# Input in four transfers, squares and sums by quarters, and unread products in TensorE's pauses

### What does this kernel compute?

```python
def rms_norm(x, g):
    xf = x.astype(jnp.float32)
    y = xf * lax.rsqrt(jnp.mean(xf * xf, axis=-1, keepdims=True) + EPS)
    return (y * g.astype(jnp.float32)).astype(x.dtype)

hn = rms_norm(h, g_mix_pre[i])                 # first place
proj = hn @ w_in[i]
...
h = h + rms_norm(merged @ w_out[i], g_mix_post[i])
hn = rms_norm(h, g_ffn_pre[i])                 # second place
f_gate, f_up = jnp.split(hn @ w_ffn_in[i], 2, axis=-1)
...
second_block(...)                              # retention, attention, experts
```

### What does the change do?

x is sent in four transfers of two tiles each, the first and third on the queue of SyncE, the second and fourth on that of ScalarE, ahead of its other loads. ScalarE squares each quarter as it lands, and TensorE sums each quarter when it is squared. Before and after the sums at both places TensorE computes ten products of the matrix of ones with itself, 128 x 128 x 128, into a bank that nobody reads at that time; they wait for no other engine's data than the ones.

```diff
-        x_loaded, cols_loaded, rows_loaded = sem("x_loaded"), sem("cols_loaded"), sem("rows_loaded")
+        x_loaded = [sem(f"x_loaded{i}") for i in range(4)]
+        cols_loaded, rows_loaded = sem("cols_loaded"), sem("rows_loaded")
...
         def _(sp):
-            sp.dma_start(X0[:, :, :], x_cm).then_inc(x_loaded, 16)
+            for j in (0, 2):
+                sp.dma_start(X0[:, 2 * j:2 * j + 2, :], x_cm[:, 2 * j:2 * j + 2, :]).then_inc(x_loaded[j], 16)
...
+            def idle_products(count):
+
+                for _ in range(count):
+                    nc.tensor.matmul(AUX[0][:, 0:P], ONES[:, :], ONES[:, :], start=True, stop=True)
+
             pe.wait_ge(ones_ready, 1)
-            square_sums()
+            idle_products(10)
+            square_sums(per=2)
+            idle_products(10)
...
             pairs_and_sums(MERGED, KT, SC, True)
+            idle_products(10)
             square_sums(per=2)
+            idle_products(10)
             loop(pairs, 5, X1, KT, 8, need_half)
...
+            for j in (1, 3):
+                act.dma_start(X0[:, 2 * j:2 * j + 2, :], x_cm[:, 2 * j:2 * j + 2, :]).then_inc(x_loaded[j], 16)
             act.dma_start(CO[:, :], cols).then_inc(cols_loaded, 16)
...
-            act.wait_ge(x_loaded, 16)
-            nc.scalar.activation(SC[:, :, :], X0[:, :, :], ACT.Square).then_inc(squares_ready, 1)
+            for j in range(4):
+                act.wait_ge(x_loaded[j], 16)
+                nc.scalar.activation(SC[:, 2 * j:2 * j + 2, :], X0[:, 2 * j:2 * j + 2, :], ACT.Square)\
+                  .then_inc(squares_ready, 1)
             root(RS)
...
             dve.wait_ge(cols_loaded, 16)
-            dve.wait_ge(x_loaded, 16)
+            for j in range(4):
+                dve.wait_ge(x_loaded[j], 16)
             rstd(0, D, EPS)
```

### What does the profiler show before the change?

How to read it: one execution, slowest core, us unless ns; L and a number is a source line. 1 busy time by engine, 2 the same in 40 slices (tenths; PEclk the granted TensorE clock), 3 DMA queues, 4 the chain that set the end, 5 groups by cost and what they waited for, 6 DMA issues and landing times.

```text
span 2412.2 us, 23228 instructions
## 1 busy us (share of the span) xinstructions
PE 2151.3 (89%) x7018; PEld 1290.0 (53%) x7018; DVE 1195.4 (50%) x2866; ACT 684.4 (28%) x1486; POOL 596.7 (25%) x545
## 2 busy tenths in 40 slices
PE   7989998999999999999988787789989998878786
PEld 6858887888885755444433222238644443322222
DVE  2982112000141034666666666643366666666675
ACT  1001201000110122334343434432343444343442
POOL 0210000000000001443434444420044444544442
PEclk9999998999999999999999999999999999999999
DMA  5434342444354325999999999973199999999997
GB/s 213 145 121 148 140 140 102 145 154 152 127 211 157 138 106 193 421 422 421 421 422 421 422 422 422 422 290 140 68 422 422 422 421 421 421 422 422 422 422 328
DMA packets 97558, 702.52 MB, mean 291 GB/s; under 512 B 10960, under 2 KB 11216, under 8 KB 12240
## 3 DMA queue, kind: packets, MB, share of 16 engines
q0 software_dynamic: 73728, 536.90, 53.5%
q1 hardware_dynamic: 21024, 149.96, 17.4%
q10 hardware_dynamic: 2736, 14.74, 1.6%
HBM read 700.51 MB, written 1.05 MB: 291 GB/s over the span
## 4 chain that ended last, share of the span: by engine, by line
PE 47%; DMA 36%; issue 7%; DVE 5%; ACT 4%; DVEq 1%; POOL 0%; POOLq 0%; PEld 0%
DMA arena<-uv,expert_index 36%; PE acc L417 27%; PE aux L752 9%; PE aux L606 3%; PE acc L445 3%; DVE arena L1362 2%; PE acc L674 1%; ACT arena L1171 1%; ACT arena L1174 1%; PE aux L487 1%; DVE arena L1670 1%; PE acc L762 0%; ACT L1171 0%; ACT L1163 0%; DVEq L107 0%
## 5 line engine op out<-in xcount | busy, mean ns | idle before, releaser
L752 PE MATMUL aux<-arena 128*128 128x512 f32 x2048 | 1011.6, 622 | 198.8 <-ACT arena L1174 192.9
L1670 DVE SCALAR_TENSOR_TENSOR arena<-arena 128x1024 f32<-128x1024 f32 x512 | 634.7, 1240 | 447.4 <-DMA arena<-uv,expert_index 446.8
L949 POOL DMA_INDIRECT arena<-uv,expert_index x512 | 571.1, 1115 | 1129.3 <-PE aux L752 655.6
L752 PEld LDWEIGHTS aux<-arena 128*128 128x128 f32 x2048 | 364.3, 192 | 750.2 <-ACT arena L1174 465.8
L417 PE MATMUL acc<-x,w_ring 128*128 128x256 f32 x2352 | 518.4, 384 | 14.5 <-DVE x L1326 9.2
L417 PEld LDWEIGHTS acc<-x,w_ring 128*128 128x128 f32 x2352 | 452.5, 193 | 79.5 <-issue 8.1
L1171 ACT ACTIVATE arena<-ident,dots 128x128 f32<-128x128 f32 x512 | 205.3, 401 | 721.2 <-DVE arena L1670 719.6
L417 PE MATMUL acc<-arena,w_ring 128*128 128x256 f32 x1032 | 224.9, 379 | 3.7 <-DVE arena L1422 1.6
L417 PEld LDWEIGHTS acc<-arena,w_ring 128*128 128x128 f32 x1032 | 195.7, 190 | 31.7 <-issue 2.6
L1174 ACT ACTIVATE arena<-arena,gate 128x128 f32<-128x128 f32 x512 | 205.5, 401 | 17.0
L936 POOL IOTA arena<- 128x512 int32 x1 | 0.6, 558 | 556.4 <-DVEq L1474 556.4
(11 more groups left out here) (219 smaller groups left out, 1169.2 us busy)
## 6 DMA issues: line engine op xcount, KB each, us to landing
w_ring<-stream SPq DMA_DIRECT2D x141, 1024.0 KB, 4.8
arena<-uv,expert_index POOLq DMA_INDIRECT x512, 14.9
row_vectors<-rows ACTq DMA_DIRECT2D x4, 1024.0 KB, 10.4
first_query_weights<-first_heads ACTq DMA_DIRECT2D x4, 1024.0 KB, 15.6
scratch<-keys ACTq DMA_DIRECT2D x2, 1024.0 KB, 6.1
x<-first_heads ACTq DMA_DIRECT2D x2, 1024.0 KB, 4.7
x<-x_cm SPq DMA_DIRECT2D x1, 1024.0 KB, 5.7
out<-arena SPq DMA_DIRECT2D x4, 256.0 KB, 4.6
```

The costliest lines, as they stand in the source:

```text
L752: last = nc.tensor.matmul(AUX[2 * tt + c][:, :], DG[:, slot, :], G[:, slot, D + c * 512:D + (c + 1) * 512], start=False, stop=closes)
L949: pool.indirect_dma_start(G[:, s % RING, :], None, uv, bass.IndirectOffsetOnAxis(ap=EIDX[:, par, s:s + 1], axis=0),).then_inc(gathered[s % ...
L1670: v.scalar_tensor_tensor(G[:, slot, 0:D], G[:, slot, 0:D], 1.0, HTM[:, tt, :], ALU.mult, ALU.mult, accum_out=HD[:, slot:slot + 1]).then_in ...
```

### What were the times without the change?

| what | value |
|---|---|
| time, median of 3 runs | 2413.22 us (2413.04 to 2415.74) |
| profiled execution | 2414.29 us, span 2412.2 us |
| TensorE products (PE) | 2151.3 us busy, 89% of the span |
| TensorE weight loads (PEld) | 1290.0 us busy, 53% |
| VectorE | 1195.4 us busy, 50% |
| ScalarE | 684.4 us busy, 28% |
| mean granted clock of TensorE | 0.983 |
| transfer of x, 1024 KB | 5.7 us to landing |

### What was expected?

TensorE was taken to bound the kernel where the change acts. Gains of 3.7 at the first sums, 1.0 behind them and 1.3 at the second site made 6.0 us together, giving 2407.2 us, range 2403.0 to 2411.5.

### Did it help?

Run time stayed within half a per cent, down by 0.33%.

The changed kernel takes 2405.28 us (median of 8 runs, 2404.8 to 2406.58); the kernel before, measured beside it, takes 2413.23 (2411.48 to 2415.74). The ratio is 0.9967, 95% interval 0.9956 to 0.9978: 7.95 us less, where 6.0 were forecast. The profiled executions took 2414.29 and 2404.86 us, with spans of 2412.2 and 2403.0, so the two traces lie 9.2 us apart.

What follows compares the result with a forecast made beforehand.

Steps and rivals of the forecast that it cites:

- Input and squares: At the kernel's beginning: squares by quarters let the first sums start near 6.7 us, about 1.8 earlier, despite a later table load.
- Warming ahead of the sums: First normalisation: ten unread products delay nothing and may warm TensorE; sums end at 11 (10.2 warm, 13 cold), gaining 3.7 us.
- Ten products behind the first sums: Pause of 4.4 us behind the first sums: products fill 2.2, leave 2.2 idle; half of some 2.0 counted, 1.0 us.
- Second place: Second site, with the same two pauses: half of 2.0 and a little in the sums give 1.3 us.
- What the beginning gains moves everything behind it forward: Whole kernel behind the beginning: products follow without a pause, so an early gain shifts all later work; no size of its own.
- The way to the other side: Strongest counter-case: clocks fall as before, quarters land later behind weights, slow unread products hold up the sums; time 2414.5 us.

### Why was the prediction right in direction, and wrong in two of its steps?

The main cause of the 7.95 us is TensorE's path through two normalisations: its sums start earlier, and it works at its higher clock for more of the time around them. In the two traces, which lie 9.2 us apart, 4.8 come at the first normalisation and 2.6 at the second; 3.2 more come at two later pauses that the change does not touch, and 1.4 are lost in the sums of the convolution. By the medians, each beside its own kernel before, the early start by quarters gives 3.06 us; with ten unread products ahead of the first sums it is 4.27; with ten more behind those sums it is 4.22, so no gain of these shows; the intervals of these three overlap, and it is the traces that show the ten ahead, with a first product of the projections at 14.76 instead of 16.54 us. The kernel with the twenty at the second place as well has the remaining 3.7.

- **Input and squares: right.** The sums were forecast to start near 6.7 us; they started at 6.76. The limit was named too: ScalarE's table load, put off by two more issues, ended at 6.07, and the first square followed at 6.08. That is why four transfers matter little: with x in one transfer and all else as changed, the first product of the projections started 0.14 us later. The page "ScalarE: Activation LUTs" of the Trainium skill, section "What ACT_TABLE_LOAD costs", gives about 1283 ns for such a load; the trace agrees, with 1.28 us.
- **Warming ahead of the sums: right, and a little undersized.** The ten products ran from 1.07 to 5.31 us at low speed and delayed nothing. The sixteen records of sums then took 3.72 us, to 10.5, where the forecast hedged between 10.2 and 13 and took 11. The first product came 4.24 us earlier instead of 3.7. Without the ten products the sums began at 0.42 us a record and took 5.33. The page "TensorE: Matmul & The Clock Gate" of the Trainium skill, section "What's actually happening", says that the clock is set by how busy the engine has been recently, with 1.2 GHz for an idle one; these two durations agree.
- **Ten products behind the first sums: wrong.** They were counted as half of what a lasting clock would be worth, 1.0 us; the kernel took 2409.57 us with them and 2409.52 without them. They shorten TensorE's rest from 4.56 to 2.33 us, and the clock fell behind the 2.33 all the same: the mean clock from 14 to 20 us was 0.72 with and without them, and the first pair of tiles took 8.9 us both times. The 9.4 of the kernel before is not their doing either, as that pair took 8.9 in the trace of a kernel whose beginning was left as before. With twenty products, which fill the pause, it took 7.2 and the kernel 2404.19 us beside 2414.94, 10.75 less.
- **Second place: right in part, undersized in the trace.** The forecast was 1.3 us. The changed kernel's trace shows 0.45 in the sums and 2.14 in the first pair, because there the clock held through a rest of 2.42 us. The same products in the kernel before left the same rest, and there the clock fell and only 0.6 us was won. Half was a fair mean and a poor size for either trace. The 0.45 in the sums is not shown to be the products' work: in a kernel without them, which has thirteen such products behind the feed-forward products instead, the sums took 5.68 us as well, against 6.14 in the kernel before.
- **"What the beginning gains moves everything behind it forward": wrong.** The sum treated the rest of the kernel as rigid. The sums of the convolution, untouched, took 6.67 us instead of 5.28, all told 1.4 of loss. Two untouched pauses of 2.47 and 2.65 us, which end near 654 and 686 us in the kernel before, kept the clock at 1.00 where it had fallen to means of 0.57 and 0.58, a gain of 3.2. With three unread products (0.7 us) put between the second place and those pauses, the clock fell at both again and the time rose to 2408.69 us, 3.4 more (2.5 when each is set beside the kernel before as measured with it). So in these traces a short pause costs about 1.6 us or nothing by when it comes after an earlier rise of the clock, and a change moves it.
- **Luck in the sum.** The time came near the forecast although the 1.0 for the ten products behind the first sums did not come and 1.4 were lost in the convolution: the 3.2 of the two later pauses, for which the sum had no term, made up for both.
- **The way to the other side did not come.** It would have had the clock fall as before everywhere and unread products holding up the sums; the sums were held up at neither place.

What stays open is what the clock does at each pause in an unprofiled execution: there is one trace for each kernel. The loss at the sums of the convolution is not the work of the products at the second place, which come later; without those products these sums took 5.65 us in one trace and 6.64 in another, although the two programs are the same up to there. How much of the 3.7 us was won in place, and how much at the later pauses, the traces show for their own executions alone. Whether a mere shift in time, without unread products at the second place, can win the same there was not measured.

### What carries over to other kernels?

Unread products pay where they warm TensorE ahead of work on the path, and where they fill a pause to its end; half a pause filled bought nothing at the first place. Before a forecast that moves the rest of a kernel rigidly, list the short pauses behind the change in which the clock falls, and give each its price as a chance. When a change looks larger than its place explains, add a delay smaller than the gain downstream: if the time jumps by more than the delay, the gain was a matter of timing.

### What did the runs show of the hardware?

- A rest of TensorE of 2.3 to 2.7 us was followed by a fall of the clock to 1.2 GHz in some traces and not in others. Behind the 2.33 us at the beginning it fell in all five traces that have it; behind the 2.42 us at the second place in one of five; behind the 2.47 and 2.65 us (2.74 in one) at the later pauses both times in six of ten traces and neither time in four. The time since an earlier rise of the clock went with it: counted from its first rise at the second place, the first of the later pauses began 248.3 to 248.4 us later where the clock held, and 248.8 to 249.1 later, in one trace 252.6, where it fell. By the time since the start it did not: that pause began at 645.8 us in two kernels, and the clock held in one and fell in the other.
- The fall can come after the work has begun again. In the kernel with no unread products at the second place the projections started at 14.80 us, six records ran at full speed in 1.40 us, and the clock fell at 16.2.
- The convolution's sums took 5.65 and 6.64 us in the traces of two programs that are the same up to there: the clock rose 4.0 and 5.9 us after they had begun. The section "What's actually happening" of "TensorE: Matmul & The Clock Gate" in the Trainium skill says of the warm-up that "it's run-variable"; the 4.0 and 5.9 us agree.
- The granted clock reads 1.00 in the first microseconds of the traces, also where records of 256 columns take 0.42 us each (eight in 3.35 us), about twice the 0.22 of full speed (nine in 1.98 us). At the start the pace of the records tells the level, not the column.
